# Experts' down products as three f16 products, with down weights split one expert ahead

## The edit

- The down products become three f16 products (high by high, high by low, low by high) of the hidden rows and the down weights; the weights' parts are scaled by 256, and the row that gates the output is scaled by 1/256 for it.
- ScalarE makes the high parts of an expert's down weights (four tiles of 128x1024) and VectorE the low parts. They lie in the memory of the residual rows, two experts' worth. The parts of expert e+1 are made ahead of the blocks of expert e, so ScalarE and VectorE now have one loop for each expert.
- The high part of the hidden rows is ScalarE's copy out of PSUM, now to f16; VectorE makes the low part, ahead of turning the next block's rows.
- The load of an expert's down weights waits for the split of the expert three before it, no longer for its products, and stands ahead of the gate and up loads.
- The residual rows are loaded in two halves behind the products of the last two experts, no longer in the router's stage.

```diff
--- before.py
+++ after.py
@@ -1102,7 +1102,6 @@
             load_down(k, sp, 1)
             load_down(k, sp, 2)
             sp.wait_ge(k.x_stored, 16 * TT)
-            sp.dma_start(k.x_tok[:, :, :], k.first_dram.rearrange("(q p) d -> p q d", p=P)).then_inc(k.x_natural, 16)
             load_gate(k, sp, 2)
             load_up(k, sp, 2)
 
@@ -1138,7 +1137,8 @@
             act.wait_ge(gate_mm, 1)
             for half in range(2):
                 rows_of = slice(half * BLOCK, (half + 1) * BLOCK)
-                nc.scalar.copy(k.gate_half[rows_of, :], gate_ps[rows_of, half * HALF:(half + 1) * HALF])
+                nc.scalar.activation(k.gate_half[rows_of, :], gate_ps[rows_of, half * HALF:(half + 1) * HALF], ACT.Copy,
+                                     scale=1.0 / W_UP)
 
         @block.vector
         def _(dve):
@@ -1294,7 +1294,11 @@
         idx = sb("idx", [BLOCK, 1], U32)
         xg, xT = sb("xg", [BLOCK, D]), sb("xT", [P, KC, BLOCK])
         sg, hid = sb("sg", [BLOCK, 2, FFN // 2]), sb("hid", [BLOCK, 2, FFN // 2])
-        hidT, y = sb("hidT", [P, FC, BLOCK]), sb("y", [P, HALF])
+        hidT, y = sb("hidT", [P, 2, FC, BLOCK], F16), sb("y", [P, HALF])
+        half_rows = lambda n: k.x_tok[:, n * TT // 2:(n + 1) * TT // 2, :]
+        down = [half_rows(n).rearrange("p t d -> p (t d)").bitcast(F16).rearrange("p (a c n) -> p a c n", a=2, c=FC)
+                for n in range(2)]
+        w_high, w_low, ht_low = k.sem("m_w_high"), k.sem("m_w_low"), k.sem("m_ht_low")
         xt_ps = k.ps("m_xt", [P, KC, BLOCK], ctx=ctx)
         gu_ps = [k.ps(f"m_gu{i}", [P, FFN], ctx=ctx) for i in range(2)]
         y_ps = k.ps("m_y_ps", [P, HALF], ctx=ctx)
@@ -1309,7 +1313,7 @@
 
         def end(eng, e):
 
-            return eng.value_load(k.block_end[0:1, e:e + 1], min_val=e + 1, max_val=SLOT_BLOCKS)
+            return eng.value_load(k.block_end[0:1, e:e + 1], min_val=e + 1, max_val=SLOT_BLOCKS - (EXPERTS - 1 - e))
 
         @block.sync
         def _(sp):
@@ -1324,11 +1328,15 @@
                              allow_slow_non_contiguous=True).then_inc(k.nat_in, 16)
             for e in range(WEIGHT_SLOTS, EXPERTS):
                 used = end(sp, e - WEIGHT_SLOTS)
+                sp.wait_ge(w_low, FC * (e - WEIGHT_SLOTS + 1))
+                load_down(k, sp, e)
                 sp.wait_ge(gu_done, 4 * used)
                 load_gate(k, sp, e)
                 load_up(k, sp, e)
-                sp.wait_ge(y_done, 2 * used)
-                load_down(k, sp, e)
+
+            def rows_in(n):
+                rows = slice(n * S // 2, (n + 1) * S // 2)
+                sp.dma_start(half_rows(n), k.first_dram[rows, :].rearrange("(q p) d -> p q d", p=P)).then_inc(k.x_natural, 16)
 
             def stage(c):
                 sp.dma_start(token_weights(k, c), k.ins["w_tok"][c * P:(c + 1) * P, :]).then_inc(k.tok_in[c], 16)
@@ -1340,10 +1348,16 @@
             sp.wait_ge(y_done, 2 * used)
             stage(4)
             stage(5)
-            sp.wait_ge(gu_done, 4 * end(sp, EXPERTS - 2))
+            used = end(sp, EXPERTS - 2)
+            sp.wait_ge(gu_done, 4 * used)
             stage(6)
-            sp.wait_ge(gu_done, 4 * end(sp, EXPERTS - 1))
+            sp.wait_ge(y_done, 2 * used)
+            rows_in(0)
+            used = end(sp, EXPERTS - 1)
+            sp.wait_ge(gu_done, 4 * used)
             stage(7)
+            sp.wait_ge(y_done, 2 * used)
+            rows_in(1)
 
         @block.gpsimd
         def _(pool):
@@ -1395,16 +1409,17 @@
 
             def Y(n, e):
                 pe.wait_ge(y_read, n + 1)
-                pe.wait_ge(k.d_in[e % WEIGHT_SLOTS], 16 * (e // WEIGHT_SLOTS + 1))
+                pe.wait_ge(w_low, FC * (e + 1))
                 for c in range(FC):
                     if c % (FC // 2) == 0:
-                        pe.wait_ge(ht_sb, 2 * n + c // (FC // 2) + 1)
-                    for half in range(2):
-                        last = nc.tensor.matmul(y_ps[half * BLOCK:(half + 1) * BLOCK, :], lhsT=hidT[:, c, :],
-                                                rhs=k.wd[e % WEIGHT_SLOTS][:, c, half * HALF:(half + 1) * HALF],
-                                                start=c == 0, stop=c == FC - 1)
-                        if c == FC - 1:
-                            last.then_inc(y_done, 1)
+                        pe.wait_ge(ht_low, 2 * n + c // (FC // 2) + 1)
+                    for i, (a, b) in enumerate(((0, 0), (0, 1), (1, 0))):
+                        for half in range(2):
+                            last = nc.tensor.matmul(y_ps[half * BLOCK:(half + 1) * BLOCK, :], lhsT=hidT[:, a, c, :],
+                                                    rhs=down[e % 2][:, b, c, half * HALF:(half + 1) * HALF],
+                                                    start=c == i == 0, stop=c == FC - 1 and i == 2)
+                            if c == FC - 1 and i == 2:
+                                last.then_inc(y_done, 1)
 
             X(0)
             first = 0
@@ -1422,25 +1437,41 @@
 
         @block.scalar
         def _(act):
-            blocks = end(act, EXPERTS - 1)
-            with act.Fori(0, blocks) as n:
+            def split(e, free):
+                act.wait_ge(k.d_in[e % WEIGHT_SLOTS], 16 * (e // WEIGHT_SLOTS + 1))
+                if e >= 2:
+                    act.wait_ge(y_done, 2 * free)
+                for c in range(FC):
+                    high_part(nc, down[e % 2][:, 0, c, :], k.wd[e % WEIGHT_SLOTS][:, c, :]).then_inc(w_high, 1)
+
+            def rows(n):
                 for i in range(2):
                     act.wait_ge(gu_done, 4 * n + 2 * i + 2)
                     nc.scalar.activation(sg[:, i, :], gu_ps[i][g_rows, 0:FFN // 2], ACT.Silu).then_inc(sg_done, 1)
                 for i in range(2):
                     act.wait_ge(ht_done, 2 * n + i + 1)
-                    nc.scalar.copy(hidT[:, 2 * i:2 * i + 2, :],
+                    nc.scalar.copy(hidT[:, 0, 2 * i:2 * i + 2, :],
                                    ht_ps[i][:, 0:2 * BLOCK].rearrange("p (c q) -> p c q", q=BLOCK)).then_inc(ht_sb, 1)
                 act.wait_ge(y_read, n + 2)
                 for half in range(2):
                     act.dma_start(k.slot_out[bass.ds(n * BLOCK, BLOCK), half * HALF:(half + 1) * HALF],
                                   y[half * BLOCK:(half + 1) * BLOCK, :]).then_inc(y_stored, 16)
-            act.wait_ge(y_stored, 32 * blocks + 32)
+
+            act.wait_ge(k.x_stored, 16 * TT)
+            split(0, None)
+            first = 0
+            for e in range(EXPERTS):
+                behind = end(act, e)
+                if e + 1 < EXPERTS:
+                    split(e + 1, first)
+                with act.Fori(first, behind) as n:
+                    rows(n)
+                first = behind
+            act.wait_ge(y_stored, 32 * first + 32)
             act.sem_inc(turn, 1)
 
         @block.vector
         def _(dve):
-            blocks = end(dve, EXPERTS - 1)
             dve.sem_inc(y_read, 1)
             dve.sem_inc(y_stored, 32)
 
@@ -1452,17 +1483,38 @@
                                                    ALU.mult, ALU.add)
                 last.then_inc(xt_sb, 1)
 
-            dve.wait_ge(k.row_gain_in, 32)
-            turned(0)
-            with dve.Fori(0, blocks) as n:
+            def split(e):
+                for c in range(FC):
+                    dve.wait_ge(w_high, FC * e + c + 1)
+                    low_part(nc, down[e % 2][:, 1, c, :], k.wd[e % WEIGHT_SLOTS][:, c, :], down[e % 2][:, 0, c, :]) \
+                        .then_inc(w_low, 1)
+
+            def rows(n):
                 for i in range(2):
                     dve.wait_ge(sg_done, 2 * n + i + 1)
                     nc.vector.tensor_tensor(hid[:, i, :], sg[:, i, :], gu_ps[i][u_rows, 0:FFN // 2], ALU.mult) \
                         .then_inc(hid_done, 1)
+                for i in range(2):
+                    dve.wait_ge(ht_sb, 2 * n + i + 1)
+                    nc.vector.tensor_tensor(hidT[:, 1, 2 * i:2 * i + 2, :],
+                                            ht_ps[i][:, 0:2 * BLOCK].rearrange("p (c q) -> p c q", q=BLOCK),
+                                            hidT[:, 0, 2 * i:2 * i + 2, :], ALU.subtract).then_inc(ht_low, 1)
                 turned(n + 1)
                 dve.wait_ge(y_done, 2 * n + 2)
                 dve.wait_ge(y_stored, 32 * n + 32)
                 nc.vector.tensor_tensor(y[:, :], y_ps[:, :], k.gate_half[:, :], ALU.mult).then_inc(y_read, 1)
+
+            dve.wait_ge(k.row_gain_in, 32)
+            split(0)
+            turned(0)
+            first = 0
+            for e in range(EXPERTS):
+                behind = end(dve, e)
+                if e + 1 < EXPERTS:
+                    split(e + 1)
+                with dve.Fori(first, behind) as n:
+                    rows(n)
+                first = behind
 
 
 def alloc_routing(k, ctx):
@@ -1823,8 +1875,9 @@
             def add_rows(t):
 
                 x = k.x_tok[:, t, :]
```

(3 more changed lines are left out.)

## The computation

```python
def hier_moe(h, w_rg, b_rg, w_re, b_re, w_gate, w_up, w_down):
    ...
    def run_block(args):
        xb, e = args
        hid = jax.nn.silu(xb @ w_gate[e]) * (xb @ w_up[e])
        return hid @ w_down[e]

    ys = lax.map(run_block, (xs, blk_expert)).reshape(n_slots, D)
    out = jnp.zeros((T + 1, D), jnp.float32).at[slot_tok].add(
        ys.astype(jnp.float32) * slot_gate[:, None])[:T]
...
        x = x + g2 * hier_moe(h, moe_w_rg[i], moe_b_rg[i], moe_w_re[i], moe_b_re[i],
                              moe_w_gate[i], moe_w_up[i], moe_w_down[i])
```

## Baseline

| | us |
|---|---|
| median of 3 runs | 2813.41 (2810.64 to 2813.62) |
| the profiled execution's own time | 2811.98 |
| its span | 2810.2 |
| TensorE busy in the span | 2524.1 (90%) |
| experts' stage, from the first gate product to the last output row | 493 to 1101 |

### One profiled run, no edit

One profiled execution on the slowest core, in us unless ns is written; L12 is line 12 of the kernel. 1 busy time (PEld: TensorE's weight loads), 2 busy tenths in 40 slices (PEclk: granted clock), 3 DMA queues, 4 the chain that ended last, 5 costly groups with the idle time before them and its releaser, 6 DMA issues. The chain is left out here.

```text
span 2810.2 us, 39777 instructions
## 1 busy us (share of the span) xinstructions
PE 2524.1 (90%) x15471; PEld 1356.5 (48%) x15471; DVE 1633.0 (58%) x2912; ACT 980.7 (35%) x1512; POOL 597.8 (21%) x489
## 2 busy tenths in 40 slices
PE   4999984989799996798899989998999999999978
PEld 3555543545455553354334447743454444444433
DVE  5788565222223334576499976544775757747842
ACT  6111452121122223564542335421543524615510
POOL 1011021000000001331432200000540722703613
PEclk8999986999999998899899989999999999999999
DMA  9555868699999997220112300053002002020051
GB/s 242 185 175 160 278 247 311 234 387 385 398 378 362 386 342 267 79 68 8 45 38 90 105 23 1 12 207 127 8 1 98 8 10 89 9 90 8 1 222 78
DMA packets 129229, 433.05 MB, mean 154 GB/s; under 512 B 27760, under 2 KB 37360, under 8 KB 120752
## 3 DMA queue, kind: packets, MB, share of 16 engines
q1 hardware_dynamic: 97680, 359.10, 34.9%
q10 hardware_dynamic: 21216, 38.97, 4.0%
q0 software_dynamic: 10176, 32.78, 3.8%
HBM read 371.86 MB, written 58.94 MB: 153 GB/s over the span
## 5 line engine op out<-in xcount | busy, mean ns | idle before, releaser
L1381 PE MATMUL m_gu<-conv_y,m_xT 128*64 128x256 f32 x1024 | 234.4, 388 | 17.4 <-DMA arena<-in_moe_w_up 15.1
L1383 PE MATMUL m_gu<-arena,m_xT 128*64 128x256 f32 x1024 | 234.4, 389 | 0.0
L2448 POOL TENSOR_TENSOR group_words<-group_words 128x1024 f16<-128x1024 f16 x64 | 149.8, 2362 | 373.6 <-PE i_pj L142 364.4
L1460 DVE TENSOR_TENSOR m_hid<-m_sg,m_gu 64x256 f32<-64x256 f32 x96 | 39.7, 413 | 324.0 <-ACT m_sg L1429 324.0
L1383 PEld LDWEIGHTS m_gu<-arena,m_xT 128*64 128x64 f32 x1024 | 143.4, 141 | 72.0 <-issue 15.3
L1403 PE MATMUL m_y_ps<-arena,m_hidT 128*64 128x512 f32 x768 | 175.4, 598 | 0.0
L1429 ACT ACT_TABLE_LOAD x48 | 61.6, 1283 | 304.3 <-issue 291.7
L1381 PEld LDWEIGHTS m_gu<-conv_y,m_xT 128*64 128x64 f32 x1024 | 143.4, 140 | 35.6 <-issue 25.3
L140 PE MATMUL i_pj<-hT,group_words 128*128 128x512 f16 x384 | 146.5, 382 | 13.3 <-DVE group_words L322 7.9
L140 PE MATMUL s_pj<-hT,arena 128*128 128x512 f16 x384 | 149.7, 390 | 0.0
L141 PE MATMUL s_pj<-hT,arena 128*128 128x512 f16 x384 | 149.4, 389 | 0.0
(11 more groups left out here) (544 smaller groups left out, 6415.1 us busy)
## 6 DMA issues: line engine op xcount, KB each, us to landing
arena<-in_moe_w_down SPq DMA_DIRECT2D x32, 2048.0 KB, 23.5
conv_y<-in_moe_w_gate SPq DMA_DIRECT2D x22, 2048.0 KB
arena<-in_moe_w_up SPq DMA_DIRECT2D x22, 2048.0 KB
hT<-in_moe_w_gate SPq DMA_DIRECT2D x10, 2048.0 KB
hT<-in_moe_w_up SPq DMA_DIRECT2D x10, 2048.0 KB
x_tok<-in_ada_w ACTq DMA_DIRECT2D x7, 2048.0 KB, 12.3
slot_out<-m_y ACTq DMA_DIRECT2D x96, 128.0 KB
arena<-in_w_gates SPq DMA_DIRECT2D x24, 512.0 KB, 4.1
```

The source lines that it names most:

```text
L1381: g = nc.tensor.matmul(gu_ps[i][g_rows, 0:FFN // 2], lhsT=xT[:, c, :], rhs=k.wg[e % WEIGHT_SLOTS][:, c, cols], start=c == 0, stop=c == KC - 1)
L1383: u = nc.tensor.matmul(gu_ps[i][u_rows, 0:FFN // 2], lhsT=xT[:, c, :], rhs=k.wu[e % WEIGHT_SLOTS][:, c, cols], start=c == 0, stop=c == KC - 1)
L1460: nc.vector.tensor_tensor(hid[:, i, :], sg[:, i, :], gu_ps[i][u_rows, 0:FFN // 2], ALU.mult) \
L2448: return tuple(k.nc.gpsimd.tensor_tensor(k.y_U[:, t % 2, n], k.adt_parts[:, n, t, heads].unsqueeze(2).to_broadcast([P, HPG, P]), k.upto16. ...
```

## A guess before measuring

TensorE was taken to set the pace, 11.84 us a block, except where it waits for weights; -19 (f16 gain) + 71 (delay) - 36 (absorbed) = +16 us, predicted 2829 us, range 2797 to 2858.

## Timing with the edit

Run time went up by 1.2%.

| | before | changed |
|---|---|---|
| median | 2812.02 us (4 runs, 2808.57 to 2813.62) | 2844.03 us (4 runs, 2842.96 to 2844.39) |
| ratio | | 1.0115, 95% interval 1.0097 to 1.0132 |
| span of the profiled execution | 2810.2 us | 2842.3 us |
| first output eviction of the experts' stage | 507.8 us | 506.7 us |
| last output eviction of the stage | 1100.3 us | 1127.3 us |

The change costs 32 us. 27 us of it lie between the start and the last output eviction of the experts' stage, and 4.6 us between that eviction and the next stage.

What follows compares the result with a forecast made beforehand.

Steps and rivals of the forecast that it cites:

- Gain of the f16 products: Down products in each block of the experts' stage: 0.9 us shorter, of which 0.4 us a block counts, 19 us in all.
- Delay at each expert: Between an expert's last block and the next sigmoid: ScalarE's four high parts delay the hidden transposes 2.3 us, 71 us over 31.
- Absorbed by waits that existed: Where the weight queue is behind, the delay falls into 25.5 us of TensorE waits and about 10 us of lower clock.
- The earlier down loads: Weight queue in the experts' stage: down loads issued earlier bring about 5 us of transfer forward; not in the sum.
- The clock behind each new pause: Down products behind new TensorE pauses: no cost forecast; lower clock counted only after existing weight waits, about 10 us.
- Residual rows: Their loads leave the start (3 us gained) and enter the end (3 us lost).
- The strongest way to the other side: ScalarE's boundary work fits under the gate products (about 7 us); only 19 us and earlier loads remain: about 2790 us; faster 0.22.

## Afterwards

### Why the prediction was right in direction and short in size

The prediction was slower by 16 us (2829 us, range 2797 to 2858). The change cost 32 us (2812.02 to 2844.03, ratio 1.0115, 95% interval 1.0097 to 1.0132).

The main cause of the measured outcome: the down weights of expert e+1 are split ahead of the first block of expert e. ScalarE's four high parts (1.045 us each) begin after the last block's stores, VectorE's four low parts (1.22 us each) begin 1.1 us and end 1.8 us behind them, and only then can VectorE form the hidden rows that TensorE waits for. At each of 30 experts TensorE pauses about 2.05 us or more, and its waits at the transposes of the hidden rows are 74.8 us in all (12.2 us before); in 20 of these 30 blocks the down products behind the pause run in part or whole at the lower granted clock (0.50 instead of 1.00; 0.70 on average over one of them), 34 us in all. With the splits moved behind the copies and evictions, though made 48 times instead of 32, the kernel took 2812.89 us, ratio 0.9989 (0.9979 to 0.9998) to the kernel before, which took 2816.26 us beside it: the loss is gone. With the splits alone on top of the kernel before it took 2905.42 us, ratio 1.0314.

The terms in turn. What was measured between the first and the last output eviction of the stage is 592.5 us before and 620.6 us after, 28.1 us more; it divides over the 47 blocks as follows, from the timelines of both kernels.

- **Gain of the f16 products: taken as 0.4 us a block, 19 us.** The mechanism was right: the down products fall from 3.65 to 2.78 us, and the next gate products then wait for VectorE's turning of the rows. The size was low: blocks without a split follow each other after 11.17 us, not 11.84, 0.67 us less, 32 us over 47 blocks. VectorE's two low parts of the hidden rows take 0.28 us each; of the 0.87 us by which the down products are shorter, only 0.20 us is lost to the wait for the turned rows, where the forecast gave up 0.5 of 0.9 us.
- **Delay at each expert: taken as 2.3 us, 71 us.** The waits at the first hidden transposes grew by 71.5 us in the account of the blocks, about 2.05 us at most of the 30. The size was right, the path was not: the sum put the whole delay on ScalarE, with a table load of 1.28 us behind the split, and left VectorE's low parts of the weights out. The changed kernel has only 3 table loads in the stage (47 before; why was not tested). In the block looked at, the sigmoids begin at 952.29 us, and VectorE's low parts, to 954.1 us, are what TensorE waited for. ScalarE alone would have delayed the transposes by about 0.8 us (an estimate: sigmoid and product take them to 953.2 us, 0.38 and 0.55 us behind 952.29; in a block without a split they come 7.06 us after the first gate product, here at 952.5 us). That 2.3 us came so near the 2.05 us is luck: a table load that was not there stood for low parts that were not counted.
- **Absorbed by waits that existed: taken as 36 us, 25.5 us of waits for weights and about 10 us of lower clock behind them.** The size was right. The 47 blocks before took 35.5 us more than 47 times 11.85 us: 25.5 us of waits for weights, 8.5 us of slow gate products behind them, and a small rest. In the changed kernel no gate product waits for weights (the 2.2 us that are left are for VectorE). The earlier down loads, named with 5 us beside this term and not in the sum, were not needed for it: with the splits alone and the down loads in their old place no gate product waited for weights either.
- **The clock behind each new pause: not in the sum. This is the step that failed.** The forecast counted the lower clock only behind the old waits and put nothing for it behind the new pauses. From the second hidden transposes to the end of the down products a block takes 3.0 to 3.1 us, but 4.1 to 5.7 us in 20 blocks, every one of them with a split ahead; together they lose 34 us. The pause is the cause: with 18 unused matmuls in it the granted clock of 540 to 700 us rose from 0.91 to 1.00, only two blocks were slow, both behind longer waits for weights, and the kernel took 2851.31 us, by the ratios (1.0135 against 1.0115) only about 6 us more than the changed kernel, though about 90 us of TensorE's work had been added.
- **Residual rows: taken as 3 us gained and 3 us lost.** The gain did not show: the first eviction comes 1.1 us earlier, but 0.9 us of that are the first block's own shorter down products, and its first hidden transposes come only 0.2 us earlier (502.44 against 502.61 us). The end of the stage waits for the second half of the rows, issued 0.1 us before the last eviction and landed 9 us later: the next stage begins 8.8 instead of 4.2 us behind that eviction. With that load issued in the next stage the gap was 4.2 us again; its effect on the whole time could not be told from zero (ratio 1.0103, interval 1.0084 to 1.0123).

So -32 + 71.5 - 35.5 + 34 = 38 us in the stage. The account by evictions gives 28 us, and blocks with a pause make up the 10 us between them. In most of these blocks the second half of the hidden rows is ready by the time the pause ends, so that its transposes follow the first ones after about 0.77 instead of 1.12 us: about 6 us. And the gate products of the next block begin 0.1 to 0.2 us earlier behind such a block, as its rows are turned by then: about 4 us. With 1 us gained up to the first eviction and 4.6 us lost behind the last one that makes 32 us. Two steps missed in opposite directions: 13 us of gain too little, 34 us of clock left out. The 10 us of small savings behind the pauses were not foreseen either, and brought the measured time nearer to the forecast than its steps were.

The strongest way to the other side in the forecast was that the split fits under the gate products and the time becomes 2790 us. That had a hole too: it did not count that faster blocks run into the transfers. The DMA engines' share was already 1.02 from 540 to 700 us and 1.00 from 700 to 900 us in the kernel before. Once the splits are off the path, the stage is at the limit of its transfers: with the splits moved the share is 1.01 to 1.02 from 600 to 1000 us, TensorE waits 32.9 us for weights and the evictions 29.8 us for stores. With almost no splitting left (64 of 1024 columns) the kernel took 2806.56 us, ratio 0.9965 (0.9951 to 0.9979): the f16 products, the new order of loads and the late residual rows together brought about 10 us.

The granted clock was 0.70 over the down products behind one pause of 2.12 us, 0.50 in a stretch behind another, and 1.00 over 540 to 700 us with the pauses filled. On this, the Trainium skill's page "TensorE: Matmul & The Clock Gate" (Part 1) says that the throttled state is the default and that activity releases it, and its section on oscillation in real kernels describes an engine that idles between groups of matmuls and goes back and forth between the two rates. By that the traces here agree.

### What to carry to other kernels

Preparing the next stage's operands ahead is free only where the engines that do it owe nothing at that moment: look at which engine's result TensorE waits for next, and put the work behind that result, even if it is done more often there. Price a new pause of TensorE with its shadow, the products at a lower clock behind it (here 34 us beside 75 us of pauses). And before counting a gain of TensorE, look at the DMA share of the same stretch: at 1.0 (600 to 1000 us in the runs with the splits off the path) faster products mostly turn into waits for weights and stores.

### What the runs showed of the hardware that was not expected

- Pauses of mostly 2.0 to 2.5 us, one in every one to three blocks of 11 to 17 us, with TensorE busy in all the rest, were enough to bring the granted clock down in 20 of 30 cases, but not in the other 10. The length of the pause does not tell the two apart: it was 2.03 to 4.92 us in the 20 and 2.03 to 2.44 us in the 10. What does was not found.
- A load still under way at the end of a stage delayed the next stage: 8.8 us with it, 4.2 us without, although nothing in the experts' stage waits for its semaphore.
- Adding 864 matmuls of 128x512 to 48 blocks cost about 6 us by the ratios (1.0135, interval 1.0112 to 1.0158, against 1.0115, interval 1.0097 to 1.0132): those in the pauses were nearly free, and the higher clock paid for most of the others. In a block without a split 18 of them cost 1.5 us (12.65 against 11.17), less than the 2.11 us that their own records span.
